# Three transposed-half banks, one sum bank, and one more tile searched in the projection stage of a sparse-attention step

### What is the reference?

```python
q_chunk = t_pos // CHUNK
adm = (jnp.arange(l_keys) // CHUNK)[None, None, :] <= q_chunk[None, :, None]
r = jax.nn.relu(jnp.einsum('bqhe,ble->bqhl', qi, ki_all).astype(jnp.float32))
score = jnp.einsum('bqhl,bqh->bql', r, wi.astype(jnp.float32))
score = jnp.where(adm, score, -jnp.inf)
_, idx = lax.top_k(score, topk)
...
s = jnp.einsum('bqhgd,bqkhd->bqhgk', q, kg).astype(jnp.float32) * (HEAD_DIM ** -0.5)
...
w = jax.nn.softmax(s, axis=-1)
return jnp.einsum('bqhgk,bqkhd->bqhgd', w.astype(v_all.dtype), vg)
...
y = jnp.concatenate([oa * jax.nn.silu(ga), ob * jax.nn.silu(gb)], axis=-1)
return y @ w_out
```

### Which lines change?

Late tiles are 30 and 31; tile 29 joins the search of the projection stage, where ScalarE now takes the odd tiles 3 to 29 and VectorE the even ones 2 to 28. In the attention stage three banks rotate for the transposed halves, whichever head they are of; both mixers sum into one bank, so the first product of a mixer waits for the mix of the one before. Mixes have a semaphore and a stream of turns of their own, apart from the uses of scores. The gate of a tile's mixer A is placed one job earlier. All strings of turns are written anew (two are shown, cut).

```diff
-SEARCHED = TILES - 3
+SEARCHED = TILES - 2
 LATE_TILES = tuple(range(SEARCHED, TILES))
...
-x14 m x16 m x6 m x26 m x2 m x23
+m x12 m x16 m x6 m x28 m x8 m
...
-ACT_TILES = (2, 4, 6, 8, 10, 12, 14, 16, 18, 20, 22, 24, 26, 28)
+ACT_TILES = (3, 5, 7, 9, 11, 13, 15, 17, 19, 21, 23, 25, 27, 29)
...
-u2 t8 u2 v4 t3 v t v u5 t3 u t v t v t u t2 v u v t3 v t4 v2 t v u4 t2 u t u t v t v t u t2 v u v t3 v t u2 t2 v u t2
+u2 t8 u2 v4 t4 u3 v2 u t3 u t v u v t u t2 u t3 v3 t6 v u3 v2 u t3 u t u v2 t4 u2 v2 t3 v t3 u2 t2 v u2 v2 u t3 u t v
...
-    if _k == 2:
+    if _k == 1:
         PLACED[_n, n_steps(_n) - 1].append(("gate", _t, 0))
...
+UNITS = list(UNIT)
+USED = {}
+for _u in UNITS:
+    if _u[0] == "score":
+        USED[_u] = len(USED) + 1
...
+def gate_at(t, b):
+
+    return UNIT["gate", t, b] + 1
...
 def mixed_by(t, b):
 
-    return UNIT["gate", t, b] + 1
+    return 2 * t + b + 1
...
-LATE_STORED = (16, 24, 30)
+TURNED_HELD = 3
+LATE_STORED = (17, 29)
...
-        t_bank = [bank[:, (4 + i) * STEP:(5 + i) * STEP] for i in range(2)]
-        oT = [bank[:, (6 + i) * STEP:(7 + i) * STEP] for i in range(2)]
+        t_bank = [bank[:, (4 + i) * STEP:(5 + i) * STEP] for i in range(TURNED_HELD)]
+        oT = bank[:, 7 * STEP:8 * STEP]
...
+            def free_slot(at):
+
+                if at >= 2:
+                    kind, n, j = UNITS[at - 2]
+                    if kind == "score":
+                        pe.wait_ge(s_used, USED[kind, n, j])
+                    else:
+                        pe.wait_ge(s_gc, 2 * n + j + 1)
+                return slots[at % 2]
...
-                    pe.wait_ge(s_c0 if h == 0 else s_c1, STEP_AT[n, g])
+                    half = 2 * STEP_AT[n, g] + h
+                    if half >= TURNED_HELD:
+                        before = half - TURNED_HELD
+                        pe.wait_ge(s_c0 if before % 2 == 0 else s_c1, before // 2 + 1)
...
-                    pe.wait_ge(s_used, mixed_by(t - 1, 0))
-                if k == 2 and g == 0 and t >= 1:
-                    pe.wait_ge(s_used, mixed_by(t - 1, 1))
+                    pe.wait_ge(s_mixed, mixed_by(t - 1, 1))
+                if k == 2 and g == 0:
+                    pe.wait_ge(s_mixed, mixed_by(t, 0))
...
-                dve.tensor_tensor(mixT[b][:, :], oT[b], mixT[b][:, :], ALU.mult).then_inc(s_used, 1)
+                dve.tensor_tensor(mixT[b][:, :], oT, mixT[b][:, :], ALU.mult).then_inc(s_mixed, 1)
...
-            take_turns(DVE_TURNS_2, p=copies(), t=tops(), u=uses(), k=gates_scaled(), l=late_close())
+            take_turns(DVE_TURNS_2, p=copies(), t=tops(), m=mixes(), u=uses(), k=gates_scaled(), l=late_close())
```

More of the change, by code:

```diff
@@ L205 @@
[L205 to L209, removed]
@@ L210 @@
-j u3 t2 j u j u3 j u11 j u4 t2 j u3 t2 j t j u j u3 t2 j u j u4 j u12 j u4 t2 j u3 t2 j t j u2 j u2 t2 j u2 j u3 j
-u12 j u4 t u2 t2 u j t j t j2 t2 j2 u4 j u21 j2 t u4 t u3 t2 j u3 t j u2 j u3 t2 j u2 j u3 j u12 j u7 t2 j t2 j t j2
-t2 j2 u2 j u23 j2 t u8 t2 u j u3 j u3 t2 j2 u4 t j u5 t j u4 t u4
+t5 j4 t2 j t2 j t2 j t j t2 j t2 j t2 j2 t3 j u4 t2 j t2 j t j t2 j u4 t2 j t2 j t j t2 j u4 t2 j u4 t2 j t j t2 j u4
+t2 j u4 t2 j t j t2 j2 u4 t2 u t j u3 t2 j t2 j u4 t2 u2 t j u2 t j t j t2 j u4 t u3 t2 j t j t j t2 j u j u4 t u2 t
@@ new lines @@
+u3 t j u3 t2 u j u3 j t2 j u4 t2 j u3 t j t j t j2 t2 j2 u5 j u4 t3 j u4 t2 j u4 t2 j2 u4 t2 j u3 t j t j t j2 t2 j2
+u9 j u7 t3 j u4 t2 j u3 j u2 t2 j u2 t2 j u4 t j u t j t j2 t2 j u2 j u7 j u4 t3 j u5 t2 j u3 j u t2 j u3 j u4 t2 j
+u3 t2 j t j2 t2 j2 u13 j u4 t3 j u6 t2 j u2 j u t2 j u2 j u5 j u4 t3 j u3 t2 j2 t2 j u2 j u11 j t u4 t2 j u3 t u3 t j
+u2 j u t2 j u3 j u4 j u6 t3 j u t2 j2 t2 j2 u17 j t u4 t2 j u3 t u3 t j u2 j u t2 j u4 j u7 j u4 t2 u t j u2 t2 j u j
+u3 t2 j u2 j u3 j u8 j u4 t2 j u3 t2 j t j u j u3 t2 j u2 j u4 j u7 j u4 t2 j u3 t2 j t j2 t2 j u4 j2 u17 j u4 t2 j
@@ L213 @@
+u3 t2 j u2 t j u3 j u2 t2 j2 u4 j u10 j u7 t2 j t2 j u3 t j2 u3 t2 j u j u4 j u10 j u4 t2 j u3 t2 j t j2 t2 j u3 j u
+j u17 j u4 t2 j u3 t2 j t u2 j2 u3 t2 j u j u3 j u16 j u4 t2 j u3 t2 j t j2 t2 j u j u3 j u21 j2 t u4 t2 j u3 t2 j u3
+j u3 t2 j u2 j u3 j u14 j u4 t2 u2 t j u j3 t2 j2 t2 u j u3 t u21
 """)
 ACT_TURNS = in_turn("""
-b36 r3 b r b2 s2 b3 s2 b2 s2 b2 s b2 s3 b3 r3 s r s2 b3 s3 b2 s3 b2 s b2 s4 r2 b3 r2 s r s2 b r b2 r2 s4 b2 s2 b2 s
-b2 s7 b4 r3 b2 r s2 b2 r3 s b2 r s b2 s3 r3 s b3 r2 s r s b r b2 r s3 b2 s2 b2 s b2 s3 r3 s b3 s3 b3 s4 b2 s2 b2 r2 s
@@ L218 @@
[L218 to L227, removed]
@@ L233 @@
-b2 r3 b2 r3 b r b r3 b2 r2 b r2 b r5 b2 r b r b r6
+b36 r3 b r b11 r3 b3 r b3 s4 b2 s2 b2 s b2 s4 b r3 s b2 r s2 b3 r3 s r s2 b2 s2 b2 s b2 s4 r b3 r3 s3 b3 r3 s r s2 b2
+s2 b2 s b2 s7 r b4 r3 b2 s r s b2 r2 s b2 r b2 s4 r2 b3 r2 s r s r s b3 r2 s3 b2 s2 b2 s b2 s3 r3 b2 s b s3 b3 s3 b2
+s3 b2 s3 r s r s r2 s r s b2 r2 s b2 r3 s b4 r3 s2 b r b r s r2 s b2 s3 b3 r s r s r2 s b2 r3 s3 b2 s4 b3 s3 b2 s2 b2
+s2 b s3 r s r2 s r s r2 s b3 r3 s5 b4 r3 b2 r s2 b2 r2 s r2 b2 r s4 b3 r s r2 s b2 r2 s r s2 b2 s3 b3 s3 b2 s2 b2 s2
@@ new lines @@
+b s2 r s r s r2 s r2 s r2 s r2 s b3 r s r2 s3 r3 s b4 r3 b2 s r s b2 r3 s b2 r2 s r s2 b3 s r s b2 r3 s r s2 b2 r s3
+b3 s3 b2 s b2 s2 b s r2 s r s3 r2 s r2 s r2 s b3 r2 s r2 s3 b4 r3 b2 r s b r s b r3 s b2 r s3 b r s r2 s b3 r2 s r2 s
+b3 r2 s r s b s b2 s2 b2 s b2 s3 b s4 r2 s r s r3 s r s r3 s r s r2 s b3 r2 s r2 s3 b4 r3 s b2 r b r2 s b r2 s b2 r
+s2 b s r2 s r2 s r s r s r3 s b3 r2 s4 b4 r3 b2 s2 b s b s b2 s2 b r2 s r s3 r2 s r3 s r2 s r s r3 s b3 r2 s r s3 b4
+r3 s b3 r3 b s r2 s b2 r s2 b r s r2 s r2 s r2 s b3 r2 s r2 s r2 s b4 r s b2 s b2 s2 b2 s2 b s3 r s r2 s r3 s r s r3
@@ new lines @@
+s r s r3 s r s r3 s b3 r2 s r s5 b4 r3 s b3 r3 b s r2 s b2 r s2 b r s r3 s r s r3 s r s r3 s b3 r2 s r s2 r b4 r2 s
+b3 r b s r b2 r s r s b s r2 s b r3 s r s r3 s r s r3 s b4 r2 s r2 s2 b3 r3 s b s b2 s b2 r s b2 r3 s2 b r s r s b r3
+s r s r3 s r s r3 s b4 r2 s r2 s2 b3 r3 s2 b s b2 s b2 s b2 s b r2 s r2 b s2 r s r2 s r3 s r s r3 s r s r3 s r s r3 s
+b4 r3 s3 b3 r3 s2 b3 r2 s b2 r3 s b2 r2 s2 b s r2 b r s r s r3 s r s r3 s r s r2 b4 r7 s b3 s b3 r s r2 b2 s r b2 r2
+s2 b r s b r3 s r s r3 s r3 s r2 s r2 s b4 r3 s r s2 b3 r3 s b3 s2 b2 s b2 s b r s r2 s b r s2 r2 s r3 s r2 s r2 s r2
@@ L234 @@
+s r3 s r2 s r2 s b4 r3 s b3 r3 s b3 s r2 b2 s b2 r3 s b r s2 b r3 s r2 s r2 s r3 s r2 s r3 s r2 s r2 s b4 r3 s r s2
+b3 r3 s b3 s2 b2 s b2 s b r s r b r s r s2 r2 s r3 s r2 s r2 s r3 s r2 s r7 b4 r4 s3 b4 r3 s b4 r3 s b2 r3 s b s r2 s
+b r3 s r3 s r3 s r2 s r3 s r3 s b4 r2 s r2 s r2 b3 r s2 b2 s b s b s2 b s b2 s b r b s r3 s b2 r3 s b2 r3 s r3 s r2 s
+r3 s r2 s r3 s r6
 """)
 POOL_TURNS = in_turn("""
-n7 a5 n2 a4 n a n a6 n a3 n a2 n a5 n a8 n a3 n2 a3 n a9 n a5 n a5 n2 a16 n a3 n a7 n2 a17 n a4 n a9 n2 a21 n a4 n a9
@@ L238 @@
-n2 a19 n a4 n a15 n2 a24 n a3 n a15 n2 a24 n a2 n a20 n2 a27 n a2 n a21 n a4 n a24 n a4 n a22 n a6 n a23 n a4 n a25 n
-a4 n a25 n a4 n a35 n a2 n a25 n2 a41 n a25
+n7 a5 n2 a5 n2 a4 n a5 n a4 n a5 n a3 n a4 n a8 n a3 n3 a14 n a4 n a8 n2 a15 n a4 n a7 n2 a21 n a6 n a7 n a3 n a16 n
+a4 n a11 n2 a24 n a3 n a15 n a3 n a21 n a3 n a15 n2 a28 n a3 n a20 n a3 n a21 n a4 n a21 n a4 n a28 n a4 n a24 n a4 n
+a23 n a4 n a25 n a6 n a27 n a4 n a32 n a3 n a27 n a33
 """)
 DVE_TURNS = in_turn("""
-w26 h q w8 h q h q h q s4 h s5 q s18 h c q s7 h q s12 h s3 q s13 c h s6 q s7 h s3 q s14 h s5 c s5 q s6 h s6 q s16 h s
@@ L244 @@
-c s5 q s6 h s8 q s10 h s3 c s7 q s8 h s7 q s9 h s2 c s8 q s5 h s11 q s7 h s c s10 q s5 h s10 q s8 h c s10 q s2 h s12
-q s7 h c s11 q s3 h s13 q s5 c h s13 q s5 h s12 q s c s h s13 q s5 h s13 q c h s13 q s8 h s10 c q s4 h s12 q s7 h s c
-q h
+w26 h q w8 h q h q s9 h s3 q s22 h q s2 h s3 q s17 h s2 c q s10 h q s12 h s3 q s14 h c s5 q s5 h s7 q s17 h c s5 q s8
+h s6 q s14 h c s6 q s9 h s5 q s11 c h s9 q s5 h s8 q s9 h s c s11 q s5 h s11 q s6 c h s12 q s4 h s9 q s7 h c s14 q s4
+h s12 q c h s13 q s5 h s12 q s4 c h s15 q s5 h s11 q c s h s13 q s7 h s12 q c s h s15 q s6 h s10 c q s4 h s13 q s6 h
@@ L247 @@
+s c
 """)
[L250 removed]
+ACT_TILES = (3, 5, 7, 9, 11, 13, 15, 17, 19, 21, 23, 25, 27, 29)
 PE_TURNS_2 = in_turn("""
[L254 to L256 removed]
@@ new lines @@
+t v t2 u t u v2 t3 v t3 u2 t2 u v u v2 t2 u2 t2 v t2 v t2 u3 t u t4 v4 t u2 t3 u t2 v3 t u2 t3 v u t u v2 t2 u2 t2 v
+t2 v u t2 u2 v2 t6 u2 t3 u2 v2 u v2 t4 v2 t3 u2 t3 v u t v u v2 t u t u t2 u t2 v3 t3 u t3 u2 t3 u2 v u t2 v4 t3 u t3
+v2 u2 t v2 t u t u2 t3 v2 t3 u t3 u t2 u2 v2 u t3 v3 t3 u t u t u t2 v u v3 t u2 t3 u2 t v t3 u t2 u2 v3 u t3 v t5 v
+u v3 t u2 t3 u t2 v3 t u2 t3 u t3 u v3 t2 v u2 t3 u2 v t3 u t3 u2 v3 u t3 v t5 u v4 t u2 t3 u t3 u2 t v3 t u2 t3 v3 t
+u2 t3 u2 t v2 t3 u t2 v3 t3 u2 t3 u t2 u2 v u t2 v4 t3 u t3 u t u t u2 v4 t4 u t u t3 u2 v4 t3 u t4 u t u v4 t3 u t3
@@ new lines @@
+u t2 u2 v4 t3 u t3 u t u t u2 v4 t3 u t3 v u2 t2 u2 t v3 t u t3 u t3 u2 v3 u t3 v t3 v3 t u2 t3 v u t3 u2 t3 u v4 t3
```

(98 more changed lines are left out.)

136 lines of the change are left out of this document (19 added, 117 removed).

### What did one profiled run look like?

The page is one execution under the profiler, slowest core; times in us unless marked ns, Lnnn a source line. Parts: engine busy times, 40 slices in busy tenths (PEclk is TensorE's granted clock), DMA queues, the critical chain, the costliest instruction groups (busy, mean ns, idle before and its releaser), DMA issues. The chain is left out here.

```text
span 4790.7 us, 79182 instructions
## 1 busy us (share of the span) xinstructions
PE 4229.2 (88%) x26505; PEld 2707.6 (57%) x26505; DVE 3335.9 (70%) x6604; ACT 3571.5 (75%) x7099; POOL 1606.9 (34%) x1358
## 2 busy tenths in 40 slices
...
DMA packets 202414, 283.03 MB, mean 59 GB/s; under 512 B 50544, under 2 KB 134096, under 8 KB 201104
## 3 DMA queue, kind: packets, MB, share of 16 engines
...
...
## 5 line engine op out<-in xcount | busy, mean ns | idle before, releaser
L715 PE MATMUL bank<-w,x 128*128 128x512 f32 (+1 forms) x2848 | 1218.3, 583 | 77.5 <-ACT ring L816 64.6
L1157 DVE TENSOR_SCALAR_CACHE_REDUCE ties<-score,cand 128x512 int8<-128x512 f32 (+12 forms) x416 | 975.8, 2346 | 81.6 <-POOL score L1033 67.0
L715 PEld LDWEIGHTS bank<-w,x 128*128 128x128 f32 x2848 | 550.9, 197 | 653.5 <-issue 524.1
L921 ACT ACTIVATE act_junk<-score,a_cand,a_sign 128x384 int8<-128x384 f32 (+13 forms) x420 | 879.5, 2094 | 14.0
L1650 POOL TENSOR_TENSOR near_bias<-table,mask 128x2048 f32<-128x2048 f32 (+1 forms) x32 | 129.9, 4060 | 1731.4 <-DVE part L1958 1716.0
L1958 DVE CUSTOM_DVE_ANT_0 row<-bank,mask 128x512 f32<-128x512 f32 (+3 forms) x1024 | 620.9, 636 | 117.4 <-PE bank L1683 115.0
L1783 ACT ACTIVATE row<-row,top 128x1024 f32<-128x1024 f32 (+7 forms) x640 | 632.4, 991 | 35.4 <-DVE top L1974 34.8
L2062 DVE COPY pT<-bank 128x512 f32<-128x512 f32 (+2 forms) x704 | 424.9, 604 | 322.6 <-PE bank L1699 318.0
L1699 PE MATMUL bank<-ident,row 128*128 128x128 f32 x4224 | 602.2, 282 | 34.5 <-DVE pT L2062 25.2
L731 PE MATMUL bank<-kiT,qi 128*128 128x512 f32 (+3 forms) x1136 | 396.6, 486 | 245.1 <-ACT relu L851 244.8
L1683 PE MATMUL bank<-kT,qb 64*128 64x256 f32 (+1 forms) x4352 | 568.8, 392 | 19.9 <-DVE mixT L2002 12.3
(11 more groups left out here) (256 smaller groups left out, 4768.0 us busy)
## 6 DMA issues: line engine op xcount, KB each, us to landing
...
```

The costliest lines, as they stand in the source:

```text
L715: ins = pe.matmul(p_bank[n % 2][:, 0:n1 - n0], held[:, c * P:(c + 1) * P], w[:, c, n0:n1], start=(c == 0), stop=(c == KC - 1))
L921: tick(act.activation(junk, row, ACT.Sign, bias=c, scale=back, accum_out=a_sum[:, :]))
L1157: n = tick(dve.tensor_scalar(ties[:, 0:width], row, c.bitcast(F32), 0.0, ALU.is_ge, ALU.add, accum_out=counts[:, i:i + 1]))
```

### What were the times without the change?

| | |
|---|---|
| median of 3 executions | 4791.02 us (4787.87 to 4791.69) |
| profiled execution, its own time | 4792.48 us |
| profiled execution, span | 4790.7 us |
| TensorE busy (matmul) | 4229.2 us, 88% |
| VectorE busy | 3335.9 us, 70% |
| ScalarE busy | 3571.5 us, 75% |
| GpSimd busy | 1606.9 us, 34% |
| late search on ScalarE, counting passes (L1816) | 434.9 us, 360 instructions |
| projection stage | up to about 2170 us of the span |
| attention stage | from there to about 4190 us |

### What was expected?

The attention stage was taken to be bound by TensorE, with only its gaps to win; the projection stage was to pay for tile 29's search. -45 + 30 = -15 us gave 4776 us, range 4735 to 4825.

### Faster or slower?

Change in run time: -0.61%.

| | before | after |
|---|---|---|
| median, same series | 4791.35 us (4 runs) | 4760.43 us (4 runs, 4759.76 to 4762.95) |
| ratio | | 0.9939, 95% interval 0.9927 to 0.9952 |
| span of the profiled execution | 4790.7 us | 4758.3 us |
| first scores of the attention stage start | 2193.8 us | 2240.6 us |
| last product of the attention stage starts | 4188.6 us | 4155.2 us |

What follows compares the result with a forecast made beforehand.

Steps and rivals of the forecast that it cites:

- 45 us back in the attention stage: Attention stage: of about 100 us of TensorE gaps, 45 us were expected to go.
- 30 us lost in the projection stage: Projection stage: tile 29's search and the newly dealt tiles were expected to make it 30 us longer.
- Both signs: Attention stage shorter, by 45 us, and projection stage longer, by 30 us.
- The step that failed: Attention stage: matmuls unchanged, only gaps go, 45 us; projection stage: most added tests fit into free time, 30 us longer.
- one late tile less: Attention stage: takes about a third of the late search's 435 us from ScalarE.
- the free time of VectorE and ScalarE: Projection stage, last 150 us of scoring: VectorE busy 60 and ScalarE 92 us, so most added tests should fit.
- tile 29's own search: Projection stage: 31 tests of about 3.9 us, starting only when GpSimd has summed tile 29's scores.
- the strongest way to the other side: Projection stage grows by 70 us, single sum bank leaves 35 us back in attention stage: 4826 us; slower had chance 0.3.

### Why was the prediction right, and where its sizes were not?

The kernel went from 4791.35 to 4760.43 us, 0.6% faster. The forecast was 4776 us, faster with a chance of one half, from two terms: 45 us back in the attention stage and 30 us lost in the projection stage. Both signs held; both sizes were too small, 80 and 47 us, and their errors partly cancelled. That the kernel became faster at all was luck as far as this forecast goes: by the gaps alone, which gave 21 us, against the 47 us, it would have become 26 us slower.

**Main cause: TensorE changes less often between kinds of matmul.** The step that failed said that the change leaves TensorE's matmuls in the attention stage as they are, so that only its gaps can go. The matmuls are the same 19304, but their busy time fell from 1893.7 to 1834.1 us, three quarters of the 80 us; the gaps gave 21 us (101.2 to 80.6), less than the 45 that were counted on. A run of products or of transposes costs a fixed 0.15 us beside its matmuls, as the timeline shows by products in runs of 16, 32 and 64 (1.03, 1.90 and 3.65 us). In the trace TensorE goes from one array shape to another 1227 times in place of 1581. When only this was partly taken back in the changed kernel, by products and transposes changing places, 120 changes more cost 16 us and 240 more cost 34 us, nearly all of it in the attention stage, at 0.14 us each.

How far does that go? With one late tile less alone, order and banks as before, the stage took 1980.8 us, so order and banks together are worth 66 us of it. At 0.14 us the 354 changes are an estimated 50 us. The gaps gave another 9 us (89.7 to 80.6). The some 7 us that are left are not explained by a run; in the kernel before, runs of 32 products took 1.97 us in the median, 0.07 us more than in the changed kernel, and that in 125 runs would be about as much. What held these runs was not measured.

The Trainium skill, "TensorEngine Tiling (Array Packing)", section Key Properties, says that changing the tiling mode, rather than the tile, drains TensorE. The trace agrees that there is a price: scores use 64*128 of the array there, transposes 128*128 and products 128*64, and a change costs 0.14 to 0.15 us. That this time is a drain no run here shows.

**The third bank's part.** With two banks a transpose must wait for the copy of the one two before it, which waits for a product three steps back. In the new order 134 transposes would by that wait for a product that stands later in the same order; with three banks none does. So this order needs the third bank. That is read from the program. Neither an order with so few runs on two banks nor the old order on three banks was tried, so the banks' own share is not measured.

**ScalarE's relief was not the source, but may be a condition.** The forecast counted on one late tile less to give TensorE its gaps back. That part of the change alone, with the order and banks of before, gave the attention stage 14 us and cost the projection stage 46 us: the kernel took 4825.97 us, 0.75% slower. On the other side the new order with three late tiles took 4975.03 and 5128.93 us with two placements of the tests, as TensorE waited for copies and exponentials behind them. ScalarE had 183 and 172 us more to do in the attention stage there than in the changed kernel, and the stage became some 264 and 418 us longer. So late work in ScalarE's fixed order can cost more than its own time; how much of that a good placement would avoid is open.

**The projection stage.** The forecast was 30 us, with tile 29's close as the last thing, since most of the tests should fit into the free time of VectorE and ScalarE. Their tests grew by 75 and 45 us, near the 75 and 55 that were reckoned. The step that failed took that free time for room; in a fixed order the searches also stand ahead of work that the others wait for. Two chains show it, and they ended almost together.

GpSimd's last sum of scores ended the stage, at 2226.3 us in place of 2182.0 us. GpSimd waited 52 us in the last two tiles in place of 25: 22.2 us in one wait for VectorE's head sums, 12.2 us for ScalarE's relu, and 15.6 us that the profile does not name but that ended 0.1 us after a relu that ScalarE ran behind tile 29's first three tests.

The other chain is tile 29's own search, which the forecast put at 31 tests of 3.9 us, 121 us. A test took 3.6 us, 4.5 us with the small operations around it, and ScalarE's work for the other tiles stands between the tests, so that the search ran from 1996.6 to 2190.6 us, 194 us. The close after it took 32 us, near the 30 us that were counted on, and was done 3.6 us before GpSimd's last sum. Taken by itself, this chain ends 41 us behind the 2182.0 us of before.

**The single sum bank** cost little: TensorE waited 10.2 us for mixes ahead of products, where the strongest way to the other side had it hold the stage's gain at 35 us.
